# A decoder layer on eight cores: the pooling map folded into its projection, k^T v of two heads per product, and moved sample work

### What does this kernel compute?

```python
def _layer(x, ...):
    h = _rmsnorm(x, g_mix)
    u, q, k, v, og, zr, ga, gb = jnp.split(h @ w_in, IN_SPLIT_IDX, axis=-1)
    # branch A: pooled = mean over the last 2/4/8/16 tokens minus the token; 4 groups of 128 channels
    mixed = jnp.einsum('btgc,gcd->btgd', pooled, w_group)
    y_a = (mixed.reshape(u.shape) * scale) @ w_pool_proj          # 512 -> 1024
    # branch B: gated linear attention, 4 heads, k of 64 and v of 128 per head
    o, new_S = _gla(qh, kh, vh, loga, gla_S)     # per chunk: S = decay * S + k^T v
    o = o * rsqrt(mean(o * o) + EPS) * g_gla_norm * silu(og)
    y_b = o @ w_gla_proj
    x = x + (sigmoid(ga) * y_a + sigmoid(gb) * y_b) @ w_out
    # SwiGLU channel mixer, 1024 -> 2816 -> 1024
    gate, up = jnp.split(_rmsnorm(x, g_ffn) @ w_ffn_in, 2, axis=-1)
    return x + (silu(gate) * up) @ w_ffn_out     # then a last RMSNorm
```

### What does the change do?

The pool map and the channel scale are folded into the projection once: `wps` scales the map's columns on GpSimd, `wp` makes `wprime` = (map times scale) times `w_pool_proj` in 8 products of 512 columns, in pass 0, and ScalarE copies them out; `g2` of branch A then reads `pooled` and `wprime`, in both passes. The slab of `w_pool_proj` is loaded once, and one place earlier. k^T v of a prompt unit is two products of 128 by 256 in place of four of 64 by 128; half of each result is not used, and VectorE updates the state in four pieces in place of two. In pass 0 the head scaling `sC` goes behind `sB`, over three buffers in place of two. The update of the sample states (`smp`) is issued in pairs at other places, with its decay later. A PSUM bank of a branch B product is free after the first of its two VectorE steps. The last RMSNorm's small sums go from GpSimd to VectorE, and the last unit but one is written in two halves. The end of the diff, which moves `fl` and `fw` accordingly, is left out, as are buffer addresses.

```diff
-        first = [('a', 0), ('a', 3), ('a', 2), ('a', 1), ('ssb', 0)] if p == 0 else [('a', 3), ('a', 0), ('a', 2), ('a', 1)]
-        out += [(p, k, x) for k, x in first + [('a', j) for j in range(4, 12)]]
+        first = [('a', 0), ('a', 3), ('a', 2), ('a', 1), ('ssb', 0), ('a', 5)] if p == 0 else [('a', 3), ('a', 0), ('a', 2), ('a', 1)]
+        out += [(p, k, x) for k, x in first + [('a', j) for j in (4, 6, 7, 8, 9, 10, 11)]]
...
+            add(('wps',))
...
+            jp = take(0, 'a', 5)
...
-            if 1 <= t <= nU:
+            if p and 1 <= t <= nU:
                 side.append(('sC', p, units[t - 1]))
             if t < nU:
                 side.append(('sB', p, units[t]))
                 if units[t] == 'S':
                     side[-1] += (jss,)
+            if not p and 1 <= t <= nU:
+                side.append(('sC', p, units[t - 1]))
...
             for j in range(4):
                 add(('qk', p, 'B', j, jq))
                 yield 1.73
-                for b in (['A'] if has_s else ['A', 'B']):
-                    add(('pm', p, b, j))
-                yield 0.44
+                if has_s:
+                    for half in range(2):
+                        add(('wp', j, half, jp))
+                    yield 0.44
             drop(jq)
             if has_s:
-                for g in range(4):
-                    add(('pm', 0, 'T', g))
-                yield 0.2
+                drop(jp)
             j0 = take(p, 'a', 4)
-            jp = take(p, 'a', 5)
             if has_s:
-                for i, cost in enumerate(gate(p, 'a', 0, j0, jp, cols[:1])):
+                for i, cost in enumerate(gate(p, 'a', 0, j0, None, cols[:1])):
                     if i < 5:
                         add(('winl', i))
                     yield cost
                 add(('gf',))
                 flush()
-                for g in range(4):
-                    add(('pm', 0, 'B', g))
-                    yield 0.22
-                yield from gate(p, 'a', 0, j0, jp, cols[1:])
+                yield from gate(p, 'a', 0, j0, None, cols[1:])
             else:
-                yield from gate(p, 'a', 0, j0, jp, cols)
+                yield from gate(p, 'a', 0, j0, None, cols)
             drop(j0)
             j1 = take(p, 'a', 6)
-            yield from gate(p, 'a', 1, j1, jp, cols)
+            yield from gate(p, 'a', 1, j1, None, cols)
             drop(j1)
-            drop(jp)
...
+                add(('smk', 0))
                 add(('oS', j0, j1))
+                add(('smp', 0))
...
+        side, late = [], []
         if has_s:
-            add(('smp1', 0))
-            side += [('smp2', c) for c in range(8)]
             side += [('pf', k) for k in range(NX)]
             for k in range(8):
                 side += [('pfs', k), ('pfa', k)]
+            side.insert(12, ('smp', 4))
+            late.append(('smq', 0))
...
+            if late and ticks['n'] % 2 == 0:
+                add(late.pop(0))
             if ticks['n'] % 4 == 0 and side:
                 s = side.pop(0)
                 add(s)
+                if s[0] == 'smp':
+                    late.append(('smq', s[1]))
...
                         add(('dS', gi, *jd))
+                        add(('smp', 2 if gi == 0 else 6))
+                        late.append(('smq', 2 if gi == 0 else 6))
...
                     add(('fq', 1, 512, 256))
+                    add(('dn', (p, gi, 1, u, 256), 256, j1))
                     add(('fl',))
-                    add(('dn', (p, gi, 1, u, 256), 256, j1))
-                    add(('ff', p, wait.pop(0)))
+                    add(('fh', wait[0], 0))
                     add(('fq', 2, 768, 256))
...
             if p == 1:
                 add(('fw', order[-1]))
+                add(('fh', wait.pop(0), 1))
             else:
                 add(('ff', p, wait.pop(0)))
...
-    ofb = [sb(f"ofb{i}", [128, 512], BF16) for i in range(2)]
+    ofb = [sb(f"ofb{i}", [128, 512], BF16) for i in range(3)]
...
-    sqb = sb("sqb", [128, 512])
+    sqb = zrT
+    vS = sb("vS", [128, 512], BF16)
...
-            elif what == 'pm':
-                p, blk, g = s[1:]
-                c0, n = BLK[blk]
-                if once('d_wpg'):
-                    e.wait_ge(*at('d_wpg'))
-                e.wait_ge(*at('pooled', p, blk, g))
-                out = bank(('pm', p, blk, g), ('pmE', p, blk, g))
-                ins = e.matmul(out[:, 0:n], lhsT=wpg_b[:, g * 128:(g + 1) * 128], rhs=pooled[:, g, c0:c0 + n], start=True, stop=True)
-                ins.then_inc(*up('pool_mm', 'pm', p, blk, g))
+            elif what == 'wp':
+                g, half, j = s[1:]
+                slab(j, ('wp', g, half))
+                e.wait_ge(*at('wps'))
+                ins = e.matmul(bank(('wp', g, half), ('wpE', g, half))[:, :], lhsT=wg_s[:, g, :],
+                               rhs=w4(j)[:, g, half * 512:(half + 1) * 512], start=True, stop=True)
+                ins.then_inc(*up('pool_w', 'wp', g, half))
...
                 out = bank(('kv', p, u), ('Sf', p, u))
-                for h in range(4):
+                for c in range(2) if u != 'S' else ():
+                    ins = e.matmul(out[:, c * 256:(c + 1) * 256], lhsT=kl[:, c * 128:(c + 1) * 128],
+                                   rhs=vTM[:, u, c * 256:(c + 1) * 256], start=True, stop=True)
+                for h in range(4) if u == 'S' else ():
                     ins = e.matmul(out[(h % 2) * 64:(h % 2) * 64 + 64, (h // 2) * 128:(h // 2 + 1) * 128],
-                                   lhsT=kl[0:r, h * 64:(h + 1) * 64], rhs=vTM[0:r, us, h * 128:(h + 1) * 128], start=True, stop=True)
+                                   lhsT=kl[0:r, h * 64:(h + 1) * 64], rhs=v_of(u)[0:r, h * 128:(h + 1) * 128], start=True, stop=True)
...
                 p, kind, half, blk, c = key
                 oc = half * 4 + c
-                slab(j, ('g2',) + key)
                 if kind == 'a':
+                    if once('wpE'):
+                        e.wait_ge(*at('wpE', 3, 1))
                     for b in {'X': ['A'], 'Y': ['A', 'B'], 'Z': ['B', 'T'], 'A': ['A'], 'B': ['B']}[blk]:
-                        if once('pmE', p, b):
-                            e.wait_ge(*at('pmE', p, b, 3))
-                else:
+                        if once('pooled', p, b):
+                            e.wait_ge(*at('pooled', p, b, 3))
+                else:
+                    slab(j, ('g2',) + key)
                     for u in units_in(p, blk):
                         if once('ofT', p, u):
                             e.wait_ge(*at('ofT', p, u))
                             if u == 'S':
                                 e.wait_ge(*at('ofTS'))
-                ins = feature(('g2',) + key, ('mg',) + key, lambda k: w4(j)[:, k, oc * 128:(oc + 1) * 128],
+                ins = feature(('g2',) + key, ('mg' if kind == 'a' else 'mgb',) + key,
+                              lambda k: (wprime if kind == 'a' else w4(j))[:, k, oc * 128:(oc + 1) * 128],
                               pooled if kind == 'a' else ofT, blk, K=4)
                 ins.then_inc(*up('branch_mm', 'g2', *key))
...
                 ins.then_inc(*up('down_mm', 'dS', gi))
-            elif what == 'smp2':
-                c = s[1]
-                e.wait_ge(*at('smp1', c))
-                out = bank(('smp', c), ('smpA', c))
-                for s2 in range(2):
-                    for h in range(4):
-                        ins = e.matmul(out[(h % 2) * 64:(h % 2) * 64 + 64, (s2 * 2 + h // 2) * 128:(s2 * 2 + h // 2 + 1) * 128],
-                                       lhsT=kdm[c % 2][0:SR, s2, h * 64:(h + 1) * 64], rhs=vTM[0:SR, 8, h * 128:(h + 1) * 128],
-                                       start=True, stop=True)
-                ins.then_inc(*up('sample_mm', 'smp', c))
...
-                    e.activation(out=sqb[:, g * NS:(g + 1) * NS], in_=ps('u', p, blk, g)[:, 0:NS],
+                    if g == 0:
+                        e.wait_ge(*at('d_hist'))
+                    e.activation(out=xe[g][:, :, 15:19], in_=ps('u', p, blk, g)[:, 0:NS].rearrange("p (s t) -> p s t", s=16),
...
                     e.wait_ge(*at(*before))
                 n = 256 if u == 'S' else 512
...
-                e.wait_ge(*at('pm', p, blk, g))
-                e.activation(out=pooled[:, g, c0:c0 + n], in_=ps('pm', p, blk, g)[:, 0:n], func=AF.Copy,
-                             scale=pscale_c[:, g:g + 1]).then_inc(*up('pool_out', 'pmE', p, blk, g))
+            elif what == 'wp':
+                g, half, j = s[1:]
+                e.wait_ge(*at('wp', g, half))
+                e.activation(out=wprime[:, g, half * 512:(half + 1) * 512], in_=ps('wp', g, half)[:, :],
+                             func=AF.Copy).then_inc(*up('pool_wo', 'wpE', g, half))
             elif what == 'sA':
                 p, u = s[1:]
                 if u in ('S', 0, 1):
...
+                        for h in range(2):
+                            pr = slice(h * 64, h * 64 + 64)
```

(141 more changed lines are left out.)

7 lines of the change are left out of this document (removed).

### What does the profiler show before the change?

The page is one execution under the profiler, slowest core; times in us unless marked ns, Lnnn a source line. Parts: engine busy times, 40 slices in busy tenths (PEclk is TensorE's granted clock), DMA queues, the critical chain, the costliest instruction groups (busy, mean ns, idle before and its releaser), DMA issues.

```text
span 889.6 us, 14630 instructions; the slowest of 8 cores (887.1 to 889.6 us)
## 1 busy us (share of the span) xinstructions
PE 864.2 (97%) x4901; PEld 442.0 (50%) x4901; DVE 425.3 (48%) x701; ACT 259.9 (29%) x519; POOL 133.7 (15%) x249
## 2 busy tenths in 40 slices
PE   5999899999999999999999999999999999999996
PEld 2444566654664566456644444444444444444443
DVE  4675565656435323432257765565641421231246
ACT  4573533223322223012235533332221011101123
POOL 5545122002100001000112001110210000000012
PEclk9999999999999999999999999999999999999999
DMA  8984782549929834945795984472862935352503
GB/s 201 221 150 64 107 146 43 79 98 178 144 55 174 177 48 82 170 81 91 101 213 139 207 201 67 66 113 48 131 108 43 155 68 90 55 93 48 95 33 157
DMA packets 57275, 100.94 MB, mean 113 GB/s; under 512 B 40866, under 2 KB 41506, under 8 KB 50036
## 3 DMA queue, kind: packets, MB, share of 16 engines
q0 software_dynamic: 10768, 66.72, 46.2%
q1 hardware_dynamic: 46436, 33.31, 15.2%
HBM read 140.12 MB, written 11.53 MB: 170 GB/s over the span
## 4 chain that ended last, share of the span: by engine, by line
PE 91%; DMA 3%; issue 1%; DVE 1%; ACT 1%; POOL 1%; DVEq 0%; ACTq 0%; POOLq 0%
PE ps L711 58%; PE ps L719 29%; DMA xres<-xp 2%; DMA ring<-w_f 1%; PE ps L727 1%; PE ps L882 1%; PE ps L809 0%; POOL gst L1500 0%; PE ps L872 0%; PE ps L849 0%; PE ps L798 0%; PE ps L883 0%; PE ps L986 0%; PE ps L836 0%; DVE ofb L1377 0%
## 5 line engine op out<-in xcount | busy, mean ns | idle before, releaser
L711 PE MATMUL ps<-hT,ring 128*128 128x512 bf16 (+3 forms) x2720 | 503.6, 342 | 2.9 <-DVE R L1397 1.5
L711 PEld LDWEIGHTS ps<-hT,ring 128*128 128x128 bf16 x2720 | 260.4, 98 | 227.7 <-issue 8.2
L719 PE MATMUL ps<-ring,R 128*128 128x512 bf16 (+1 forms) x968 | 209.7, 377 | 0.0
L1451 DVE TENSOR_TENSOR R<-ps,sgt 128x364 bf16<-128x364 f32 (+2 forms) x110 | 65.6, 597 | 233.1 <-PE ps L711 225.2
L719 PEld LDWEIGHTS ps<-ring,R 128*128 128x128 bf16 x968 | 94.1, 98 | 112.5 <-issue 1.6
L1168 ACT ACTIVATE sgt<-ps 128x364 f32<-128x364 f32 (+2 forms) x110 | 57.4, 522 | 313.4 <-PE ps L711 310.4
L1460 DVE TENSOR_TENSOR xres<-xres,ps 128x512 f32<-128x512 f32 (+1 forms) x97 | 65.7, 680 | 64.5 <-PE ps L719 64.5
L1134 ACT ACTIVATE sgt<-ps 128x364 f32<-128x364 f32 (+2 forms) x80 | 41.7, 522 | 103.5 <-PE ps L711 71.3
L711 PE MATMUL ps<-R,ring 128*128 128x364 bf16 (+2 forms) x320 | 70.2, 342 | 1.1 <-ACT R L1095 0.6
L997 ACT ACTIVATE R<-xres 128x1024 bf16<-128x1024 f32 (+2 forms) x42 | 43.5, 1035 | 80.3 <-DVE xres L1407 41.4
L1530 POOL DMA_DIRECT2D ring<-w_f x34 | 18.7, 550 | 288.0 <-PE ps L711 192.6
(11 more groups left out here) (145 smaller groups left out, 505.3 us busy)
## 6 DMA issues: line engine op xcount, KB each, us to landing
ring<-w_f POOLq DMA_DIRECT2D x30, 1024.0 KB, 12.3
ring<-w_a POOLq DMA_DIRECT2D x23, 1024.0 KB, 11.3
y_p<-xres SPq DMA_DIRECT2D x15, 512.0 KB, 2.6
xres<-xp POOLq DMA_DIRECT2D x8, 512.0 KB, 11.8
R<-xp SPq DMA_DIRECT2D x8, 512.0 KB, 8.3
xres<-xp SPq DMA_DIRECT2D x8, 512.0 KB, 32.9
ring<-w_f POOLq DMA_DIRECT2D x4, 768.0 KB, 12.0
R<-sgla SPq DMA_DIRECT2D x2, 1024.0 KB, 11.8
```

The costliest lines, as they stand in the source:

```text
L711: ins = e.matmul(out, lhsT=wk(k), rhs=src[:, k, c0:c0 + n], start=(k == 0), stop=(k == K - 1))
L719: ins = e.matmul(out, lhsT=src[:, k, c0:c0 + r], rhs=rk(k), start=(k == 0), stop=(k == K - 1))
L1451: e.tensor_tensor(out=actb[:, f, c0:c0 + n], in0=ps('fu', *key)[:, 0:n], in1=sgt[si][:, 0:n], op=ALU.mult).then_inc(*up('act', 'act', *key))
```

### How fast was the old version?

| | |
|---|---|
| time, median of 3 runs | 890.72 us (890.6 to 891.74) |
| the profiled execution | 891.6 us; span 889.6 us on the slowest core, 887.1 to 889.6 over the cores |
| TensorE matmul | 864.2 us busy, 97% of the span, 4901 matmuls |
| VectorE, ScalarE, GpSimd | 425.3 (48%), 259.9 (29%), 133.7 us (15%) busy |
| the chain that ended last | 91% TensorE, 3% DMA, 1% each VectorE, ScalarE, GpSimd and issue |
| granted TensorE clock | 0.997 to 0.999 over the cores |

### Faster or slower?

The kernel now needs 1.3% more time.

The kernel after the change takes 902.93 us (median of 4 runs, 900.43 to 904.61), beside 891.23 us for the kernel before on the same chip: ratio 1.0127, 95% interval 1.0098 to 1.0156. It is slower by 1.3%, where 886.0 us was forecast.

The account below looks back on a forecast made before the run. TensorE, busy for 97% of the span, was taken to bound the kernel. Products -2.9 us and waits -1.6 us, together -4.5 us, took 890.7 to 886.2 us, and a little from the end to 886.0 us; range 883.8 to 888.9 us.

Parts of the forecast that it names:

- the stage of the attention units is not limited by it: VectorE's state update: four pieces in place of two load VectorE where it is not the limit; no size given.
- -2.9 us of products: TensorE: pool map's 5.5 us of products go, 8 new products of 512 columns cost 2.6 us; net -2.9 us.
- -1.6 us of waits: TensorE: two waits go with the pool map, 1.0 us and 0.6 us.
- 1.0 us before the pool map: TensorE's wait before the pool map's own products, expected to go with the map: 1.0 us.
- 0.6 us before a branch projection: TensorE's wait before the branch projection, for ScalarE's copy of the pooled block, expected to go: 0.6 us.
- The new products: 8 products of 512 columns in place of the pool map, done once, at 0.32 us each: 2.6 us.
- k^T v was set to nothing: 64 products, 4.8 us, become 32 of 256 columns, 3.8 to 6.1 us: -1.0 to +1.3, counted as nothing.
- The rival that was named: Attention stage opening: TensorE stands 7 us for the projection's slab, needed one place earlier: 893 us; slower at all: 0.06.

### Why was the prediction wrong?

- **The step that failed.** The prediction counted only what TensorE no longer does, its products and its own waits. It said of VectorE that the stage of the attention units is not limited by it, and it put at nothing, without a reason, what a buffer that is free earlier does to the transfers. So it forecast 886.0 us from 890.7. Measured were 902.93 us, and the main cause lies in what it left out. In the profiled run, on six of eight cores, a head copy (scaled attention heads, carried transposed out of one of three buffers) landed up to 39.1 us after its issue, where none had taken over 17.0 us before; VectorE stood up to 20.0 us at the head scaling that uses the buffer next, with the gate merges behind it in its order, and TensorE up to 17.9 us behind VectorE. With the copies made plain and those of three units held back by a chain of tiny copies, and nothing else altered, the change took 18.0 us more (one run).
- **Why the copies were late.** Before, two slab loads (1 MB of weights each) ran ahead of the broadcast of the RMSNorm gains, their last piece starting at 109.5 to 113.8 us over the cores, and the next load was issued at 123 us, when the copies of units 0 and 1, queued behind the broadcast, had landed (by 121.7 us). The change frees the pool projection's buffer at once, which makes it three loads, with the last piece at 116.1 to 119.6 us, and makes TensorE faster, which brings the next load to 119 us, among the copies. With the transposed copies made plain ones of the same bytes, the change takes 888.5 us as it is, 882.9 us with the load at 119 us put off, and 882.9 us with one of the three loads put off. That these two moves also make the transposed copies late is inferred from this. The Trainium skill, "DMA: Bandwidth & Descriptors", section "Queues, rings and completion order", says that a DMA engine serves the queues it has work for in turn, packet by packet. The trace fits where loads and copies run together without trouble: with plain copies, core 0 moved 205 copy pieces of 128 bytes beside 189 load pieces of 8 KB from 106 to 116 us, about one for one. With transposed ones, core 7 moved 128 of 256 bytes beside 199 of 8 KB from 100 to 110 us, at the usual 30 and 785 ns. How many pieces an engine takes in a turn, these counts don't show.
- **Why it was worse with transposed copies.** Making the 52 copies plain takes the change from ratio 1.0127 to 0.9964, and leaves the kernel before where it was (0.9992). On the slow cores transposed copies and the slab load slow each other, piece by piece; plain copies beside the same load don't. The counts and mean durations below are worked out from the DMA records of the trace. Why they do so is not shown, only where it happened. When the load's first piece moved (122.4 to 125.5 us), the broadcast was through on cores 1, 5 and 7, and 788 to 993 copy pieces had moved since 117 us (a copy has 512); there TensorE waited 0, 4.2 and 0 us. On the other five cores 26 to 116 of the broadcast's 512 larger pieces were left, 63 to 279 copy pieces had moved, and TensorE waited 10.4 to 18.2 us. No run puts off one of the two loads with transposed copies, and none puts the head scaling alone back in its old place, though it issues the first copy 3 us later; what share these have in the 902.93 us is open.

```
             core 4, after           core 7, after           core 0, after, plain copies
us           256 B      8 KB         256 B      8 KB         256 B      8 KB
120 to 125   307 x 199  10 x 4889    995 x 37   77 x 627       0        0
125 to 130   120 x 130  19 x 1591    995 x 46   51 x 631     222 x 21   72 x 839
130 to 135   344 x 173  41 x 841     494 x 19   0            1314 x 19  56 x 628
135 to 140   204 x 383  12 x 4121     18 x 33   0            512 x 18   0
140 to 145   214 x 339  13 x 641     512 x 23   0            481 x 18   0
(count of pieces that start in the stretch x mean ns; 256 B are the head copies of units 0 on, 8 KB the slab load)
```

- **The clock took part of it.** TensorE of core 4, idle from 129 to 147 us, was granted 0.50 from 132 us to 152 us, so also for the first 5 us of work after the wait. Its span is 21.6 us over that of core 7, of which waits for merges are 18.2 us; most of the rest is the clock (eight gate products took 2.58 us right after the wait, 1.40 us before it) and waits near the start (7.1 against 5.8 us in one group).
- **The gain was there, and mis-sized.** The forecast was -2.9 us of products and -1.6 us of waits, together -4.5 us. On a core without late copies it was about double. Core 7, for one, which had no late copy, went from 887.5 to 877.8 us, -9.7 us; with plain copies and one of the three loads put off the ratio is 0.9884, -10 us. The residual step of the output projection on core 7 starts first at 189.8 us in place of 196.3 (pass 0) and last at 642.3 us in place of 651.5 (pass 1): 6.5 us come from pass 0 up to there, 2.7 us from there to the end of pass 1's output projection, the rest from the end. Before, then after:

```profile
L1407 DVE SCALAR_TENSOR_TENSOR xres<-ps,xres x32: 680/691/692, 196.3 to 651.5; 128x512 f32<-128x512 f32 x32
```

```profile
L1428 DVE SCALAR_TENSOR_TENSOR xres<-ps,xres x32: 680/691/693, 189.8 to 642.3; 128x512 f32<-128x512 f32 x32
```

- **Which term of the gain was off.** The waits. Two were counted, 1.0 us before the pool map and 0.6 us before a branch projection. But between 84 and 165 us TensorE of core 7 had been idle for 3.7 us and is idle for none: its waits for merges on VectorE went too, 1.5 and 0.6 us. The two waits of before that were not counted, and the stretch before and after (window, its length, TensorE's busy us and matmuls; then its weight loads, VectorE, ScalarE, GpSimd, the granted clock and DMA):

```profile
PE ps L711 <- DVE R L1397: 1.5, 2, 1.1
...
PE ps L711 <- DVE R L1401: 0.6, 1, 0.6
```

```profile
84.00:165.00 81.00, 77.26 (x588) 47.94 (x587) 49.93 (x118) 31.84 (x75) 15.87 (x24) 1.00 0.67 105
```

```profile
84.00:165.00 81.00, 81.00 (x606) 52.80 (x605) 59.41 (x141) 30.76 (x73) 15.82 (x24) 1.00 0.58 105
```

- **The other terms.** The new products took 2.4 us, where 2.6 us were reckoned. k^T v was set to nothing within 3.8 to 6.1 us. It came out at the upper bound, 6.1 us, by busy time; but busy ends are modelled, and from the start of a unit's first such product to the next other product it was 0.24 us before and 0.22 us now, so it lost nothing. TensorE of core 7 was also idle 1.8 us less before 84 us; why is open, since on core 5 it was 0.2 us. The last 0.8 us of core 7's gain could not be put down to a row.
- **The rival that was named was the wrong one.** The prediction's way to the other side had TensorE standing for the slab of the pool projection, now needed earlier, at 893 us. No core shows a wait of the new products for that slab. The loads that mattered were two that TensorE didn't wait for: the third one at 95 us, which the freed buffer let in, and the next, now at 119 us.

### What carries over to other kernels?

A change that frees a buffer sooner, or makes the busy engine faster, also moves transfers. Before counting it as a gain, list which loads it will issue earlier and which small copies run in that stretch, and find who stands, in order, for those copies. A copy with some 19 us of slack (on core 4, 39.0 us to land, of which VectorE stood 20.0 us) can be the next limit; and the slowest of eight cores is the one that meets it.

### What did the hardware show?

Transposed copies beside a slab load that began among them, on core 4: from 120 to 150 us the 256-byte pieces went from about 20 to 30 ns to means of 130 to 450 ns, and 8 KB pieces of the load, usually 625 to 900 ns, to means of 4 to 5 us in two windows of 5 us, with 30 to 85 GB/s moved while the DMA share was 1.02 to 1.60 from 130 to 155 us. The first copy of that backlog landed 39.0 us after issue. With plain copies, the 256-byte pieces took means of 19 and 21 ns beside the load (core 0, 125 to 135 us). The Trainium skill's "DMA: Bandwidth & Descriptors" (section "Rules for kernel authors") says in its row on two transposes from different queues, which is about wrong data: "A transpose next to ordinary DMAs needs nothing". It says nothing of time there, and in time this trace shows a cost.
